# Loading x once, turning it on TensorE, and loading the first query block's panels fold by fold

## The chip, the cores and the metric

The kernel runs on all 8 cores of one Trainium2 chip. Each core computes 64 of the 512 tokens and every core loads all the weights for itself. The metric is the device time of the slowest core, in microseconds (us); lower is better.

## The reference: one decoder block

```python
p = x @ w_in                                     # x is (512, 1024), f32
h, bg, cg, q, k, v, gates = split(p)
y_conv = bg * conv3_causal(cg * h)
q, k = partial_rope(q, cos, sin), partial_rope(k, cos, sin)
a = softmax(q1 k1) - lam * softmax(q2 k2)        # 8 heads, two components of 64
y_attn = rmsnorm(a @ v) * (1 - lam_init)
merged = sig(g_conv) * (y_conv @ w_conv_out) + sig(g_attn) * (y_attn @ w_attn_out)
x = layernorm(ALPHA * x + merged @ w_o)
# expert stage, per token and head (8 heads)
qq = x @ w_pq; s = qq . sub_keys; top 16 of 128 on each side, top 16 of their 256 sums
u_sel, v_sel = u_tab[e_idx], v_tab[e_idx]        # 128 experts of 1024 f32 each per token
x = layernorm(ALPHA * x + sum(g * gelu(u_sel . x) * v_sel))
```

## The kernel before

A token's row of 1024 is held as two halves, so 64 tokens fill 128 partitions. The kernel has two stages.

**The mixers.** All matrices come through one ring in SBUF of 24 slots, each a panel of [128, 1024] f32 (512 KB). `ORDER` lists the panels, and SyncE (SP) loads them two at a time (a pair is 1 MB, 8 KB a row), except the first six, which come one by one. A pair is loaded into its slots once the two panels that it replaces have been used: TensorE (PE) counts used panels in the semaphore `ring.used`. SP is also held back at three other places, of which one matters here: ahead of `w_o`'s panels it loads the first part of the sub-keys, and waits there until the attention product is done (`ax_done`, L1012).

The keys of all 512 tokens are computed on every core, so x is needed whole. x comes twice. Four panels `x` hold its transpose, which the key products read: ScalarE (ACT) writes the rounded part `x_hi`, VectorE (DVE) the rest `x_lo`, and a key head is three passes of 8 matmuls (`x_hi` by `wk_hi`, `x_lo` by `wk_hi`, `x_hi` by `wk_lo`; GpSimd, POOL, writes `wk_lo`). For head 0 (L449 to L462) the passes are cut into pieces that follow the x panels as they land. Four panels `x_rows` hold x as rows; they come after the panels of c and feed `rows_hi` and `rows_lo`, the operands of the attention product at L568.

DVE goes from `x_lo` to the rotary tables (L779 to L761) and then rotates the key heads and the queries, while PE works through key heads 1 to 3, q, key heads 4 and 5; in the middle of key head 5 PE turns the queries (L283, `turn_queries`).

**The expert stage.** After the first layer norm, PE turns x1 (L1097) and computes the queries in four folds of 256 columns by two halves (`queries`, folds 0 and 1 from the panels `pq01`, folds 2 and 3 from `pq23`), scores them against the sub-keys, and DVE picks 16 experts per fold. POOL issues the gathers: 128 indirect DMAs of 512 KB each (L1053), fold by fold, first 16 rows of `u_tab` and then 16 of `v_tab`, at most 8 in flight. They land in the same ring. Gathers 8 to 15 wait for fold 1's queries (their slots hold `pq01`) and gathers 16 to 23 for fold 3's. DVE multiplies the u rows with x1 (L1255), PE adds the v rows up (L1129), and a last layer norm ends the kernel.

## Time and profile before

| what | us |
|---|---|
| median of the runs shown (411.75, 416.34, 442.48) | 416.34 |
| the profiled execution, device time | 415.22 |
| its span on the slowest core (core 6) | 413.4 |
| spans of the eight cores | 403.7 to 413.4 |
| bytes moved by one core | 128.53 MB |

The profiled execution was 1.1 us faster than the median of the runs shown, and its slowest core's span is 1.8 us shorter than its device time. Times below are microseconds from the start of the span. PE, PEld (weight loads), DVE, ACT and POOL are the engines, and "q" after an engine is its sequencer, which issues DMAs.

### The profile page before, as it was taken

The numbers are of one execution on the slowest core, as the hardware profiler recorded it, in microseconds if no ns is written. First come the engines' busy times: TensorE is split into PE (matmuls) and PEld (weight loads), VectorE is DVE, ScalarE is ACT, GpSimd is POOL, SyncE is SP. The second block draws the span as 40 slices with busy tenths as digits, with TensorE's granted clock in tenths as the row PEclk, the third lists the DMA queues.
The fourth block names the chain that finished last, engine by engine and source line by source line (L and its number), as shares of the span: only waits on it lengthen the run. The fifth ranks groups of instructions, "written<-read, shape, count | busy, mean of one in ns | idle before, by whom it ended". The sixth has DMA issues, their size and how long they took to land.

```text
span 413.4 us, 4446 instructions; the slowest of 8 cores (403.7 to 413.4 us)
## 1 busy us (share of the span) xinstructions
PE 282.3 (68%) x1660; PEld 157.2 (38%) x1660; DVE 209.4 (51%) x484; ACT 64.7 (16%) x108; POOL 173.2 (42%) x152
## 2 busy tenths in 40 slices
PE   7999989899999999985681096708540076300764
PEld 5685736422348875543340052404210032100431
DVE  1798997516310321237079985778037810387103
ACT  3433033152311220111023110010000000000100
POOL 3281340072000000005656877766467755576710
PEclk9999999999999999999685575957985579855698
DMA  7999999999999999998999999999999999999991
GB/s 163 319 332 339 331 329 336 341 335 332 299 276 344 334 301 315 350 364 268 289 331 321 323 295 322 312 331 321 318 322 323 328 317 321 317 326 326 310 328 48
DMA packets 29359, 128.53 MB, mean 311 GB/s; under 512 B 4097, under 2 KB 4745, under 8 KB 22554
## 3 DMA queue, kind: packets, MB, share of 16 engines
q0 software_dynamic: 18656, 67.15, 50.5%
q1 hardware_dynamic: 10384, 60.90, 44.8%
q10 hardware_dynamic: 298, 0.20, 0.3%
q8 instruction: 13, 0.21, 0.2%
q14 instruction: 8, 0.07, 0.1%
HBM read 127.98 MB, written 0.26 MB: 310 GB/s over the span
## 4 chain that ended last, share of the span: by engine, by line
DMA 36%; PE 32%; DVE 18%; issue 11%; POOL 2%; ACT 1%; SPq 0%; DVEq 0%; POOLq 0%
DMA ring<-in_v_tab,expert 18%; DMA ring<-in_u_tab,expert 9%; DMA ring<-in_panels 9%; PE proj L184 7%; PE scores L1129 6%; PE scores L568 5%; DVE ring L1255 4%; PE proj L487 4%; PE scores L462 3%; POOL ring L1053 2%; PE turn L493 2%; PE proj L585 2%; PE turn L283 1%; DVE kT L804 1%; DVE k_partner L799 1%
## 5 line engine op out<-in xcount | busy, mean ns | idle before, releaser
L1129 PE MATMUL scores<-ring,diagonal 128*64 128x256 f32 x512 | 82.0, 448 | 107.1 <-DVE diagonal L1266 83.8
L1053 POOL DMA_INDIRECT ring<-in_u_tab,expert x64 | 65.6, 1025 | 129.4 <-DVE expert L1240 94.3
L1255 DVE SCALAR_TENSOR_TENSOR ring<-ring,x_both 128x1024 f32<-128x1024 f32 x64 | 77.2, 1225 | 63.9 <-DMA ring<-in_u_tab,expert 61.8
L1129 PEld LDWEIGHTS scores<-ring,diagonal 128*64 128x64 f32 x512 | 41.3, 158 | 148.2 <-DVE diagonal L1266 86.0
L1053 POOL DMA_INDIRECT ring<-in_v_tab,expert x64 | 72.8, 1137 | 33.6 <-issue 16.8
L404 POOL TENSOR_TENSOR wk_lo<-ring,wk_hi 128x1024 fp32r<-128x1024 f32 x8 | 20.8, 2611 | 35.0 <-ACT wk_hi L646 34.9
L184 PE MATMUL proj<-ring,own 128*64 128x512 f32 x128 | 28.3, 595 | 0.0
L184 PE MATMUL proj<-ring,x1T 128*64 128x256 f32 x128 | 19.0, 452 | 6.6 <-DMA ring<-in_panels 6.3
L1181 ACT ACTIVATE weight<-dots 128x16 f32<-128x16 f32 x4 | 0.9, 216 | 136.3 <-DVE ring L1255 136.3
L415 POOL TENSOR_TENSOR rows_lo<-ring,rows_hi 128x1024 fp32r<-128x1024 f32 x4 | 9.5, 2397 | 23.9 <-ACT rows_hi L672 23.9
L487 PE MATMUL proj<-ring,own 128*64 128x512 f32 x64 | 15.5, 604 | 1.2 <-issue 1.2
L184 PEld LDWEIGHTS proj<-ring,x1T 128*64 128x64 f32 x128 | 10.3, 161 | 14.5 <-DMA ring<-in_panels 8.6
L184 PEld LDWEIGHTS proj<-ring,own 128*64 128x64 f32 x128 | 8.8, 137 | 17.5 <-issue 17.5
L462 PE MATMUL scores<-x_hi,wk_hi 128*128 128x512 f32 x48 | 12.9, 401 | 1.8 <-ACT x_hi L679 1.8
L462 PE MATMUL scores<-x_hi,wk_lo 128*128 128x512 f32 x48 | 12.6, 394 | 0.0
L462 PE MATMUL scores<-x_lo,wk_hi 128*128 128x512 f32 x48 | 12.6, 394 | 0.1
L232 DVE BATCH_NORM_STATS2 ln_stats<-scores 128x6 f32<-128x256 f32 x2 | 0.9, 432 | 23.0 <-PE scores L1129 23.0
L914 DVE TENSOR_TENSOR conv<-zT,conv_w 128x512 f32<-128x512 f32 x2 | 1.4, 692 | 19.1 <-ACT zT L729 19.0
L774 DVE TENSOR_TENSOR x_lo<-ring,x_hi 128x1024 fp32r<-128x1024 f32 x4 | 5.9, 1494 | 10.1 <-ACT x_hi L679 10.1
L462 PEld LDWEIGHTS scores<-x_hi,wk_hi 128*128 128x128 f32 x48 | 8.6, 188 | 5.3 <-issue 1.6
L646 ACT ACTIVATE wk_hi<-ring 128x1024 fp32r<-128x1024 f32 x8 | 8.4, 1056 | 12.8 <-DMA ring<-in_panels 11.0
L804 DVE TENSOR_TENSOR kT<-kT,k_partner 128x512 f32<-128x512 f32 x8 | 9.7, 1216 | 0.3
(237 smaller groups left out, 392.7 us busy)
## 6 DMA issues: line engine op xcount, KB each, us to landing
ring<-in_panels SPq DMA_DIRECT2D x53, 1024.0 KB, 23.1
ring<-in_panels SPq DMA_DIRECT2D x6, 512.0 KB, 10.3
ring<-in_u_tab,expert POOLq DMA_INDIRECT x64
ring<-in_v_tab,expert POOLq DMA_INDIRECT x64
sub_keys<-in_sub_keys_columns SPq DMA_DIRECT2D x1, 768.0 KB, 26.4
own<-in_own_columns SPq DMA_DIRECT2D x1, 256.0 KB, 17.4
mask<-in_mask SPq DMA_DIRECT2D x1, 256.0 KB, 28.0
x<-in_own_rows SPq DMA_DIRECT2D x1, 256.0 KB, 26.7
```

Of the source, the lines that this page charges most:

```text
L184: last = self.nc.tensor.matmul(out[OWN * half:OWN * half + OWN], left(c), panel[:, HALF * half + columns.start:HALF * half + columns.stop] ...
L404: self.nc.gpsimd.tensor_tensor(self.wk_lo[:, head % 2], ring.panel(pool, FIRST[f"k{head}"]), self.wk_hi[:, head % 2].bitcast(F32), ALU.sub ...
L415: self.nc.gpsimd.tensor_tensor(self.rows_lo[:, n], ring.panel(pool, FIRST["x_rows"] + n), self.rows_hi[:, n].bitcast(F32), ALU.subtract).t ...
L462: last = nc.tensor.matmul(out, by[:, P * c:P * c + P], x[:, c], start=(at == 0), stop=(at == len(order) - 1))
L487: nc.tensor.matmul(own[OWN * half:OWN * half + OWN], self.own[:, k + odd], panels[odd][:, HALF * half:HALF * half + HALF], start=(k + odd ...
L493: last = nc.tensor.matmul(halo[TILE * tile:TILE * tile + TILE], self.halo_tile[:, k + odd], panels[odd][:, HALF * half:HALF * half + HALF] ...
L568: last = nc.tensor.matmul(scores[:, c % 4], rows[:, tile, P * c:P * c + P], probs[:, tile], start=(n == 0), stop=(n == len(passes) - 1))
L646: nc.scalar.activation(self.wk_hi[:, head % 2], panel, ACT.Copy).then_inc(self.wk_hi_taken, 1)
L804: v_.tensor_tensor(self.kT[:, slot], self.kT[:, slot], self.k_partner[:], ALU.add).then_inc(self.k_ready, 1)
L1053: self.nc.gpsimd.indirect_dma_start(self.shared.ring.rows[:, self.slot(n)], None, self.a[("u_tab", "v_tab")[table]][0], bass.IndirectOffse ...
L1129: last = nc.tensor.matmul(self.sums[OWN * half:OWN * half + OWN, part], self.diagonal[:, fold % 2, k], rows[:, first:first + HALF // 2], s ...
L1255: v_.scalar_tensor_tensor(rows, rows, 1.0, self.x1_both[:], ALU.mult, ALU.mult, accum_out=self.dots[:, fold, k:k + 1]).then_inc(self.dotte ...
```

## The change

There are two parts.

**x comes once.** The four transposed panels `x` go, and `x_rows` move to the front of `ORDER`. Each row panel is turned on PE by eight transposes (`turn_x`) into two PSUM banks, from which ACT writes `x_hi` and DVE `x_lo`. Key head 0 (`first_key`) is done in two parts of 256 tokens. The identity, which the transposes need, is loaded first on ACT's queue. The row panels stay in their four slots until c has been used, where `bias(0, ...)` releases them, so the releases come in another order (`RELEASED`, `PAIR_SLOT`).

**pq01 by folds.** The four pairs of `pq01` are loaded as two DMAs each. The first four take the columns of fold 0 of each pair, in pieces of 1 KB, and the columns of fold 1 follow ahead of `pq23`; fold 1's queries wait for them (`second_fold`).

```diff
-ORDER = (["k0"] + ["x"] * TT + ["k1", "k2", "k3"] + ["q"] * DT + ["k4", "k5"] + ["b"] * DT + ["k6", "k7"] + ["h"] * DT + ["c"] * DT
-         + ["x_rows"] * TT + ["conv_gate"] * DT + ["attn_gate"] * DT + [f"v{h}" for h in range(HEADS)]
+ORDER = (["x_rows"] * TT + ["k0", "k1", "k2", "k3"] + ["q"] * DT + ["k4", "k5"] + ["b"] * DT + ["k6", "k7"] + ["h"] * DT + ["c"] * DT
+         + ["conv_gate"] * DT + ["attn_gate"] * DT + [f"v{h}" for h in range(HEADS)]
          + ["conv_out"] * DT + ["attn_out"] * DT + ["w_o"] * DT + ["pq01"] * DT + ["pq23"] * DT)
+EARLY_ORDER = (0, FIRST["k0"], 1, 2, 3, FIRST["k1"])
+RELEASED = [n for n in range(TT, FIRST["conv_gate"])] + list(range(TT)) + list(range(FIRST["conv_gate"], PANELS))
...
+        if FIRST["pq01"] <= 2 * pair < FIRST["pq23"]:
+            self.load_fold(sp, pair, 0, self.loaded[s])
+            return
+        if 2 * pair == FIRST["pq23"]:
+            for n, late in enumerate(self.second_fold):
+                self.load_fold(sp, FIRST["pq01"] // 2 + n, 1, late)
...
+        def turn_x(n):
+            panel = ring.panel(pe, FIRST["x_rows"] + n)
+            if n >= 2:
+                pe.wait_ge(self.x_lo_taken, n - 1)
+            for c in range(DT):
+                last = nc.tensor.transpose(self.x_bank(n)[:, c], panel[:, P * c:P * c + P], shared.identity[:])
+            last.then_inc(self.x_turned, 1)
+        def first_key(part, between={}):
+            tokens = slice(2 * P * part, 2 * P * part + 2 * P)
+            high, low = (by[:, 0] for by in (self.wk_hi, self.wk_lo))
+            pe.wait_ge(self.wk_hi_taken, 1)
+            pe.wait_ge(self.x_hi_taken, 2 * part + 2)
...
+        fill(12)
+        pe.wait_ge(self.identity_loaded, 16)
+        turn_x(0)
+        spread_positions()
+        fill(4)
+        turn_x(1)
+        fill(3)
+        first_key(0, {1: lambda: turn_x(2), 2: spread_lambdas})
+        turn_x(3)
+        fill(2)
+        first_key(1).then_inc(ring.used, 1)
...
         for n in range(TT):
-            nc.scalar.activation(self.x_hi[:, 2 * n:2 * n + 2].rearrange("p a n -> p (a n)"),
-                                 ring.panel(act, FIRST["x"] + n), ACT.Copy).then_inc(self.x_hi_taken, 1)
+            act.wait_ge(self.x_turned, n + 1)
+            nc.scalar.activation(self.x_hi[:, :, P * n:P * n + P], self.x_bank(n), ACT.Copy).then_inc(self.x_hi_taken, 1)
+            if n == 0:
+                wk_high(0)
...
             out = proj.wait_free(pe, f"pq{fold}")[:, 0:2 * P]
+            if fold == 1:
+                for loaded in ring.second_fold:
+                    pe.wait_ge(loaded, 16)
```

The first place is TensorE's start, up to the first pass of key head 1. In the kernel before, the last x panel is followed by three pieces of head 0 (two matmuls each), and the names `x_hi`, `x_lo`, `wk_hi`, `wk_lo` are the operands above:

```order
L462 MATMUL scores<-x_hi,wk_hi 128x512 x2
L428 MATMUL turn<-a_rows,ones 128x256
L462 MATMUL scores<-x_hi,wk_lo 128x512 x2
L462 MATMUL scores<-x_lo,wk_hi 128x512 x2
L462 MATMUL scores<-x_hi,wk_hi 128x512 x2
L462 MATMUL scores<-x_hi,wk_lo 128x512 x2
L462 MATMUL scores<-x_lo,wk_hi 128x512 x2
L462 MATMUL scores<-x_hi,wk_hi 128x512 x8
```

In the changed kernel L489 is a turn of one x panel, L523 a filling matmul, L453 the lambdas' row, L506 a pass of one part of head 0, and L480 the first pass of head 1:

```order
L506 MATMUL scores<-x_hi,wk_hi 128x256 x8
L489 MATMUL scores<-identity,ring 128x128 x8
L506 MATMUL scores<-x_hi,wk_lo 128x256 x8
L453 MATMUL turn<-a_rows,ones 128x256
L506 MATMUL scores<-x_lo,wk_hi 128x256 x8
L489 MATMUL proj<-identity,ring 128x128 x8
L523 MATMUL scores<-qT 128x256 x2
L506 MATMUL scores<-x_hi,wk_hi 128x256 x8
L506 MATMUL scores<-x_hi,wk_lo 128x256 x8
L506 MATMUL scores<-x_lo,wk_hi 128x256 x8
L480 MATMUL scores<-x_hi,wk_hi 128x512 x8
```

The turn of the last x panel now stands behind all of head 0's first part, and all three passes of the second part stand behind that turn.

The second place is SP's queue from the sub-keys to the end of the panels. Before:

```order
L1013 DMA sub_keys<-in_sub_keys_columns 128x512
L1014 DMA count<-in_count 128x16
L1015 DMA stack<-in_stack 128x64
L165 DMA ring<-in_panels 128x2048 x8
L1018 DMA sub_keys<-in_sub_keys_columns 128x1536
L165 DMA ring<-in_panels 128x2048 x4
```

In the changed kernel L185 loads one fold's columns of a pair:

```order
L1067 DMA sub_keys<-in_sub_keys_columns 128x512
L1068 DMA count<-in_count 128x16
L1069 DMA stack<-in_stack 128x64
L178 DMA ring<-in_panels 128x2048 x4
L185 DMA ring<-in_panels 128x4x256 x4
L1072 DMA sub_keys<-in_sub_keys_columns 128x1536
L185 DMA ring<-in_panels 128x4x256 x4
L178 DMA ring<-in_panels 128x2048 x4
```

Four of the eight whole pairs are now eight half loads, four on either side of the second part of the sub-keys.

## Rows read from the trace of the kernel before

**Rows 1.** Spans and mean granted TensorE clock of some cores.

```profile
core 1: 412.2 us, clock 0.845
...
core 5: 410.3 us, clock 0.851
core 6: 413.4 us, clock 0.848
core 7: 411.2 us, clock 0.847
```

**Rows 2.** The page's 40 slices of 10.3 us each, core 6.

```profile
PEclk9999999999999999999685575957985579855698
DMA  7999999999999999998999999999999999999991
GB/s 163 319 332 339 331 329 336 341 335 332 299 276 344 334 301 315 350 364 268 289 331 321 323 295 322 312 331 321 318 322 323 328 317 321 317 326 326 310 328 48
```

**Rows 3.** Stretches of core 6: busy by engine, PEclk, DMA share, GB/s.

```profile
54.00:178.00 124.00, 122.33 (x760) 66.80 (x760) 47.05 (x97) 31.62 (x56) 14.60 (x6) 1.00 0.99 327
...
188.00:193.00 5.00, 2.53 (x24) 1.42 (x20) 4.74 (x24) 0.39 (x1) 2.93 (x3) 1.00 0.65 233
...
265.00:407.00 142.00, 59.34 (x408) 30.08 (x406) 61.88 (x133) 4.81 (x8) 84.50 (x80) 0.74 0.97 314
```

**Rows 4.** Waits of core 6: total us, times, longest.

```profile
PE proj L184 <- DMA ring<-in_panels: 6.3, 3, 4.9
...
SPq L165 <- PE turn L493: 23.8, 8, 4.4
SPq L1013 <- PE scores L568: 15.1, 1, 15.1
```

**Rows 5.** Timeline of core 6's start: start, us, engine, line, operation [idle before].

```profile
1.47 5.13 PE L478 MATMUL turn<-qT 128*128 128x256 f32 x16 [1.47 <-DVE qT L765]
...
11.17 1.06 ACT L679 ACTIVATE x_hi<-ring 128x1024 fp32r<-128x1024 f32 x1 [0.90 <-DMA ring<-in_panels]
...
15.16 0.69 PE L428 MATMUL turn<-a_rows,ones 1*128 1x256 f32 x2
...
16.35 1.06 ACT L679 ACTIVATE x_hi<-ring 128x1024 fp32r<-128x1024 f32 x1 [2.08 <-DMA ring<-in_panels]
...
17.44 1.23 DVE L774 TENSOR_TENSOR x_lo<-ring,x_hi 128x1024 fp32r<-128x1024 f32 x1 [1.92 <-ACT x_hi L679]
...
18.73 0.73 PE L462 MATMUL scores<-x_lo,wk_hi 128*128 128x512 f32 x2
...
21.29 1.98 PE L462 MATMUL scores<-x_lo,wk_hi 128*128 128x512 f32 x8
```

**Rows 6.** Timeline of core 6: DVE in the tables, PE at the turn of the queries.

```profile
23.26 0.70 DVE L756 SCALAR_TENSOR_TENSOR trig<-scores_in 128x520 f32<-128x520 f32 x1
...
23.45 5.68 POOL L404 TENSOR_TENSOR wk_lo<-ring,wk_hi 128x1024 fp32r<-128x1024 f32 x2 [1.65 <-ACT wk_hi L646]
...
23.99 2.83 DVE L757 SCALAR_TENSOR_TENSOR trig<-scores_in,trig 128x520 f32<-128x520 f32 x1
...
53.98 0.66 PE L283 MATMUL turn<-identity,q_rows 128*128 128x128 f32 x4 [1.72 <-DVE q_rows L815]
```

**Rows 7.** Timeline of core 6: from the first queries to the first gather.

```profile
178.26 3.12 PE L184 MATMUL proj<-ring,x1T 128*64 128x256 f32 x24 [0.18 <-issue]
...
181.90 1.08 PE L184 MATMUL proj<-ring,x1T 128*64 128x256 f32 x8 [0.52 <-DMA ring<-in_panels]
...
184.97 1.09 PE L1104 MATMUL scores<-identity,x1T 128*128 128x128 f32 x8
...
186.10 1.08 ACT L1166 ACTIVATE x_both<-scores 128x512 f32<-128x512 f32 x2 [1.77 <-PE scores L1104]
...
189.38 1.02 POOL L1053 DMA_INDIRECT ring<-in_u_tab,expert  x1 [94.26 <-DVE expert L1240]
...
199.91 1.08 PE L184 MATMUL proj<-ring,x1T 128*64 128x256 f32 x8 [0.91 <-DMA ring<-in_panels]
```

**Rows 8.** Timeline of core 1: fold 0's queries, first gather.

```profile
179.32 3.67 PE L184 MATMUL proj<-ring,x1T 128*64 128x256 f32 x32 [0.18 <-issue]
...
189.37 1.02 POOL L1053 DMA_INDIRECT ring<-in_u_tab,expert  x1 [93.70 <-DVE expert L1240]
```

**Rows 9.** The page's DMA issues: KB each, us from issue to landing.

```profile
out<-x SPq DMA_DIRECT2D x1, 128.0 KB, 1.9
```

**Rows 10.** The chain that ended last, its last rows of PE.

```profile
406.62 0.68 PE scores L1129 x4
```

More of the change, by code:

```diff
@@ L74 @@
 KEY_SLOTS = 6
-EARLY = 1 + TT + 1
+EARLY = TT + 2
+EARLY_ORDER = (0, FIRST["k0"], 1, 2, 3, FIRST["k1"])
 WO_CHUNKS = (0, 1, 4, 5, 2, 3, 6, 7)
 X1_HALVES = (WO_CHUNKS[:DT // 2], WO_CHUNKS[DT // 2:])
-DONE = {name: PANELS - ORDER[::-1].index(name) for name in ORDER}
-DONE["k0"] = DONE["x"]
+RELEASED = [n for n in range(TT, FIRST["conv_gate"])] + list(range(TT)) + list(range(FIRST["conv_gate"], PANELS))
+DONE = {name: RELEASED.index(PANELS - 1 - ORDER[::-1].index(name)) + 1 for name in ORDER}
+PAIR_SLOT = list(range(PAIR_SLOTS))
+for released in RELEASED[:PANELS - SLOTS:2]:
+    PAIR_SLOT.append(PAIR_SLOT[released // 2])
+PAIR_LOADS = [PAIR_SLOT[:pair + 1].count(slot) - (2 * slot < EARLY) for pair, slot in enumerate(PAIR_SLOT)]
 BLOCKS = ["q", "k4", "k5", "b", "h", "c", "conv_gate", "attn_gate", "o",
@@ L171, in panel @@
         else:
-            slot, loads = n % SLOTS, n // SLOTS + 1
-            engine.wait_ge(self.loaded[slot // 2], 16 * (loads - 1 if slot < EARLY else loads))
-        return self.rows[:, n % SLOTS]
+            engine.wait_ge(self.loaded[slot], 16 * PAIR_LOADS[n // 2])
+        return self.rows[:, 2 * slot + n % 2]
     def folded(self, pe, out, left, first, release=True, columns=slice(0, HALF), chunks=range(DT), begin=True):
@@ L384, in sync @@
                   FIRST["pq23"] // 2: lambda: load_more_keys(sp)}
-        for pair in range(PANELS // 2):
+        for n in EARLY_ORDER:
+            ring.load_early(sp, n)
+        for pair in range(EARLY // 2, PANELS // 2):
             if pair in others:
@@ L393, in key_bank, with x_bank @@
         return self.shared.proj[f"k{head}"] if head in (4, 5) else self.shared.scores[:, head % 6]
+    def x_bank(self, n):
+        banks = self.shared.proj.banks[:, 0:2] if n % 2 else self.shared.scores[:, 2:4]
+        return banks.rearrange("p b n -> p (b n)").rearrange("p (c n) -> p c n", c=DT)
     def pool(self, pool):
@@ L456, in key @@
                     pe.wait_ge(self.wk_lo_taken, head + 1)
-                if head == 0 and n == 0:
-                    pe.wait_ge(self.x_hi_taken, c // 2 + 1)
-                if head == 0 and n == 2:
-                    pe.wait_ge(self.x_lo_taken, c // 2 + 1)
                 by, x = passes[n]
                 last = nc.tensor.matmul(out, by[:, P * c:P * c + P], x[:, c], start=(at == 0), stop=(at == len(order) - 1))
-            last.then_inc(ring.used, 1 + TT if head == 0 else 1)
+            last.then_inc(ring.used, 1)
+        def turn_x(n):
[10 more added lines that the diff above has]
+            pe.wait_ge(self.x_hi_taken, 2 * part + 2)
+            for n, (by, x) in enumerate(((high, self.x_hi), (low, self.x_hi), (high, self.x_lo))):
+                if n in between:
+                    between[n]()
+                if n == 1:
+                    pe.wait_ge(self.wk_lo_taken, 1)
+                elif n == 2:
+                    pe.wait_ge(self.x_lo_taken, 2 * part + 2)
+                for c in range(DT):
+                    last = nc.tensor.matmul(self.key_bank(0)[:, tokens], by[:, P * c:P * c + P], x[:, c, tokens],
+                                            start=(n == 0 and c == 0), stop=(n == 2 and c == DT - 1))
+            return last
         def own_block(name, left, biased=False):
```

40 lines of the change are left out of this document (19 added, 21 removed).

## The prediction, made before the changed kernel was run

> **What bounds the kernel now.** Start with the slices [rows 2]: the DMA engines are busy in tenths of 9 nearly everywhere, at 320 to 340 GB/s. That invites a short sum: four panels less are 2.1 MB, which at 327 GB/s [rows 3] is 6.4 us. Before believing it, look for who waits for the bytes. In the list of waits, PE waits for ring panels 6.3 us in all, in three pieces [rows 4], and all of them lie behind 178 us. Between 54 and 178 us PE is busy 122.33 of 124 us [rows 3]. So the mixers are bound by PE, with the DMA queue just keeping up. Ahead of that, the chain of waits goes from the last x panel (16.35) over ACT and DVE's rotary tables and rotations to the turn of the queries at 53.98, for which PE had waited 1.72 us [rows 5, 6]: at the start, DVE leads PE by that much and no more.
>
> The gathers start at 189.38 [rows 7] and the last product over a gathered row starts at 406.62 [rows 10], 217.2 us for 128 gathers of 0.524 MB. At the 314 GB/s of the late stretch [rows 3] 67.1 MB take 213.7 us. So from the first gather on the kernel is a DMA stream with about 3.5 us of slack in it, the first landing included, and 6.8 us of layer norm and store behind it. What decides is when that stream starts. And just there the DMA engines ran dry: between 188 and 193 us their share is 0.65 [rows 3]. The panels were nearly all there when the first gather was issued. The stream waits for the experts, these for x1, and x1 for PE. Bytes removed ahead of it are worth nothing unless PE or DVE start earlier.
>
> **Part 1: x once.** *The start.* The same sizes land in the same order, with x second, first, third, fourth, fifth as before, so I keep the landing times: the second x panel by 11.17, the last one by 16.35 [rows 5]. Now follow PE in the new order. The turn of the second panel ends at 12.3 (eight transposes take 1.09 us, L1104 [rows 7]); ACT's copy of two PSUM banks takes 1.08 us [rows 7], to 13.4. Head 0's first part then needs three passes of 8 matmuls of 256 columns. The trace has no such matmul. Passes of 512 columns go at 1.81 us per 8, 0.226 each (21.29 to the next pass at 23.10, 1.98 with the last one's end [rows 5]). Half of that, 0.9 us a pass, is the floor; all of it, 1.8 us, is the ceiling, if the 128 by 128 weight load sets the pace. I take 1.2 us, nearer to the floor, since the transposes, with the same load and 128 columns, go at 0.14 each. Then: pass to 14.6, turn of the third panel to 15.7, pass to 16.9, the lambdas' row (0.69 [rows 5]) to 17.6, pass to 18.8, turn of the fourth panel to 19.9, ACT to 21.0, three passes to 24.6. The fill hides behind ACT. Before, head 0 ended with the piece at 18.73, and head 1 began at 19.34. So PE is 5.3 us late, and 3.6 us of that is left when the 1.72 us of waiting at the turn of the queries is used up. DVE's `x_lo` of the last panel ends at 21.0 + 1.2 = 22.2 in place of 18.67 [rows 5]: 3.6 us late too. Both chains agree on **+3.5 us**. With the floor the PE side gives 1.8; with the ceiling, head 1 begins at 28.2 and the start costs 7.2.
>
> One thing could take a little back. L757 took 2.83 us beside POOL's subtraction while L756, before it, took 0.70 [rows 6]; such meetings cost DVE some 10 us up to the queries' turn, and where they fall now is luck. I count nothing for it, and 1 us either way in the range.
>
> *The rest.* The two pairs of `x_rows` between c and conv_gate go, and so do 2.1 MB of queue. What they give is limited at once: x's rows hold four of 24 slots until c is done, so each later panel waits for the same use as before. SP was waiting for PE's products in h and c 8 times, 23.8 us in all, and 15.1 us ahead of `w_o` for the attention product [rows 4]. The queue in front of the DMA engines was the cover. A shorter queue runs dry there instead of ahead of the gathers. `rows_hi` and `rows_lo` lie off the path before and after. **0 us.**
>
> **Part 2: pq01 by folds.** On core 6 fold 0's 32 matmul records run from 178.26 to 182.98 [rows 7], 4.72 us; on core 1, where nothing was missing, 3.67 [rows 8]. The change removes this wait: **-1.1 us** on core 6 and nothing on core 1. What is late next is x1 itself, whose time no panel sets. Fold 1's columns: SP can issue them once attn_out's first panels are used, and `w_o` and all of pq01 with the sub-keys are 9.4 MB behind 148.8 (SP's wait for `ax_done`, 3.5 us later), so they are in by about 180, 9 us ahead of fold 1's queries. **0 us** there.
>
> *The price of 1 KB pieces.* There are 4096 of them, 256 for each of 16 engines, for 4.2 MB. At the stream's 327 GB/s they take 12.8 us, no more than before: 50 ns each. The nearest row is the output's store, 128 KB in rows of 1 KB, 8 for each engine, landed 1.9 us after its issue [rows 9]. Even if its whole time were packets, that is 240 ns each, an end far too high; half of it, some 110 ns, is my upper bound, since the other store of the same size shared the time. Then pq01 takes 28 us. I take 50 ns, for most of 1.9 us must be the way there and back. The Trainium skill, page DMA: Bandwidth & Descriptors, section Specifications, puts the smallest transfer at full rate at 512 B. By that rule the pieces cost nothing extra, and no row here has 1 KB loads to test it on.
>
> *The stream.* What was left of the panels when it began is a little less: **-0.3 us**, between 0 and -2 (the 3.5 us of slack include the first landing).
>
> **Sum.** Core 6: +3.5 - 1.1 - 0.3 = +2.1, 415.5. Core 1 (412.2 [rows 1]): +3.5 - 0.3, 415.4. Core 7: 414.4; core 5: 413.5. The slowest core is 2.1 us later. The profiled execution would be 415.22 + 2.1 = 417.3; it was 1.1 below the median of the runs shown, so against that median the forecast is 416.34 + 2.1 = **418.4 us**. A measurement of this kernel can tell about 2%, 8.3 us, from no change. This is within it.
>
> **The rivals.**
>
> *Gain: the start costs little and the stream starts clean.* If the 256-column passes run at the floor and DVE meets POOL less often, the start costs 0.5 to 1.8 us. The last panel of pq23 was used at 199.91, 10 us behind the first gather [rows 7], so some DMA engines were still behind with panels while others idled; with 2.1 MB less all are free, and the stream's slack shrinks by 2 us. That gives 1.0 - 1.1 - 2 = -2.1: **414.2**, and 412.5 at its best. For it: 0.65 is a mean over 16 engines. Against: core 1's gathers started at the same time [rows 8] with no wait for pq01 and its span is only 1.2 us shorter.
>
> *Slower: the 1 KB pieces at 110 ns.* The queue is full from `w_o` on, so pq01's 15 us more fall wholly behind: fold 0's columns still come in time (they have 9 us of cover), fold 1's come at about 195, 6 us after they are needed, pq23 at about 209. Gathers 8 to 15 wait for fold 1's queries, and the stream loses what the panels still occupy, about 14 us: 418.4 + 14 = **432**. It passes the 2% bound from 70 ns a piece on (20 ns by 256 are 5 us more, against 6.3 between forecast and bound). Against: the 8 KB rows sit at 50 ns per KB because of the stream's rate, not because of a cost per row.
>
> *The clock at the start.* PE's granted clock stands at its full 2.4 GHz in the first 19 slices [rows 2], but the first sixteen records after idling took 5.13 us, 0.32 each [rows 5], well above the 0.14 of the transposes at 185. Transposes with small gaps between them are now a third of PE's start. If those between 11 and 25 us ran at 1.2 GHz, the four turns and six passes on the path take twice as long, 9 us more on PE; DVE's chain gets 5. Call it +5: **423**. The Trainium skill, page TensorE: Matmul & The Clock Gate, section Part 4: PE-mode transpose, says that a transpose does not count as work for the clock gate in the way a matmul does. By that rule this rival would hold; the rows of L1104 show transposes at full pace, but behind matmuls.
>
> *The change doesn't do what it says* only in this sense: 2.1 MB less are moved for certain, but the time of the loads may simply turn into SP's waits. That is the forecast itself.
>
> **How the numbers follow.** Forecast 0.57, with its own range 415 to 422; gain 0.26; clock 0.09; 1 KB pieces 0.04; 0.04 for a gain above 2% by something not seen, such as all eight cores drawing less at once. The range from **411.0 to 426.0** leaves out the last two and the far end of the clock's case. Faster by over 2% (below 408.0): 0.05. Slower by over 2% (above 424.7): 0.07. Within: 0.88.
>
> **What the changed profile would show.** Head 1's first pass at 24 to 25 us, not 19.3; the turn of the queries at 57 to 58; x1's turn at 180 to 181; fold 0's queries in 3.7 us without a wait for the ring; the first gather at 191 to 192 on core 6; from there to the last product 216 to 217 us. GB/s lower somewhere between 80 and 150 us, where the queue runs dry. A first gather before 189 would make the forecast wrong at the start; a span from the first gather of under 213 us would make it wrong at the stream; PE waiting for the ring in fold 1 would show the pieces' price.

## The result, and the profile after

The changed kernel takes **418.69 us**, the median of six runs from 417.76 to 419.4. The kernel before, on the same chip, has by now six runs with a median of 411.91; the 416.34 of the table above was the median of the first three. The ratio is **1.0147, with an interval from 1.0097 to 1.0197**, or +6.0 us (4.0 to 8.1). By the bound of 2% that is no change; still, the interval lies wholly on the side of a loss. The forecast was 418.4 us as a time and +2.1 us as a difference. The time came out nearly to the microsecond, the difference three times too small. Ratios are of executions in which neither half of the chip was held at a lower granted clock (the 442.48 us one is left out of them), while times in microseconds are medians of all runs, so that the two need not divide out.

The profiled execution took 418.58 us, against 415.22 before. First, the spans of the cores:

```profile
core 0: 415.3 us, clock 0.849
core 1: 410.6 us, clock 0.856
...
core 3: 414.6 us, clock 0.852
core 4: 416.8 us, clock 0.848
core 5: 412.6 us, clock 0.846
core 6: 414.7 us, clock 0.853
core 7: 412.9 us, clock 0.845
```

Set these beside [rows 1]. Core 1 lost nothing (412.2 before), although its first gather came 2.4 us later; the span of one core in one execution scatters by some microseconds. Core 6 lost 1.3 us, core 7 lost 1.7, core 5 lost 2.3. The large losses are on cores that [rows 1] left out: core 4 went from 406.0 to 416.8, core 3 from 403.7 to 414.6, core 0 from 408.7 to 415.3. The mean over eight cores went from 409.66 to 413.99: +4.3.

The page's 40 slices, now of 10.4 us each, core 4:

```profile
PEclk9999999999999999999865597657985578955698
DMA  7999999689999989999999999999999999999991
GB/s 154 353 329 341 323 338 327 223 281 311 317 293 331 338 248 297 311 320 306 281 322 334 265 301 326 342 318 357 313 336 328 315 298 332 319 289 337 307 328 46
```

Stretches of core 4: start and end, length, busy us of PE, PEld, DVE, ACT and POOL, then granted clock, DMA share and GB/s:

```profile
57.00:181.00 124.00, 122.54 (x761) 66.99 (x760) 49.00 (x103) 31.09 (x55) 15.81 (x6) 1.00 0.94 300
80.00:150.00 70.00, 68.80 (x382) 34.14 (x383) 22.27 (x41) 18.76 (x32) 10.40 (x4) 1.00 0.91 295
```

In the mixers PE is as busy as it was [rows 3], and the DMA queue moves 300 GB/s where it moved 327. The 2.1 MB that are no longer loaded show as thinner slices (223 and 281 at 73 to 94 us, 248 near 150) and not as an earlier anything. The granted clock is at its full 2.4 GHz through 19 slices, as before.

Now the start, on core 4. Read it from the top as a queue that PE works off in order; what matters is how few brackets there are:

```profile
9.40 1.04 PE L489 MATMUL scores<-identity,ring 128*128 128x128 f32 x8
...
11.42 1.99 PE L523 MATMUL scores<-qT 128*128 128x256 f32 x8
...
13.25 1.04 PE L489 MATMUL proj<-identity,ring 128*128 128x128 f32 x8
...
14.12 1.46 PE L523 MATMUL scores<-qT 128*128 128x256 f32 x6
...
15.49 1.19 PE L506 MATMUL scores<-x_hi,wk_hi 128*128 128x256 f32 x8
...
16.52 1.03 PE L489 MATMUL scores<-identity,ring 128*128 128x128 f32 x8
...
17.31 1.19 PE L506 MATMUL scores<-x_hi,wk_lo 128*128 128x256 f32 x8
...
20.12 1.03 PE L489 MATMUL proj<-identity,ring 128*128 128x128 f32 x8
...
21.19 1.02 ACT L732 ACTIVATE x_hi<-proj 128x1024 fp32r<-128x1024 f32 x1 [2.57 <-PE proj L489]
...
22.25 1.23 DVE L828 TENSOR_TENSOR x_lo<-proj,x_hi 128x1024 fp32r<-128x1024 f32 x1 [2.37 <-ACT x_hi L732]
22.36 1.19 PE L506 MATMUL scores<-x_hi,wk_hi 128*128 128x256 f32 x8 [0.34 <-ACT x_hi L732]
23.38 1.12 PE L506 MATMUL scores<-x_hi,wk_lo 128*128 128x256 f32 x8
24.34 1.12 PE L506 MATMUL scores<-x_lo,wk_hi 128*128 128x256 f32 x8
25.30 2.00 PE L480 MATMUL scores<-x_hi,wk_hi 128*128 128x512 f32 x8
...
57.95 0.62 PE L302 MATMUL turn<-identity,q_rows 128*128 128x128 f32 x4
...
181.32 0.41 PE L1154 MATMUL scores<-identity,x 128*128 128x128 f32 x2 [0.21 <-DVE x L281]
...
182.25 3.67 PE L203 MATMUL proj<-ring,x1T 128*64 128x256 f32 x32 [0.18 <-issue]
...
192.30 1.02 POOL L1107 DMA_INDIRECT ring<-in_u_tab,expert  x1 [98.86 <-DVE expert L1297]
...
408.74 0.44 PE L1186 MATMUL scores<-ring,diagonal 128*64 128x256 f32 x2 [0.18 <-DMA ring<-in_v_tab,expert]
```

From 9.40 us to head 1's first pass at 25.30 PE waits once, for 0.34 us. It never waits for a panel of x: the kernel's pace at the start is PE's own list of turns (L489), fills (L523) and passes (L506). The turn of the queries at 57.95 has no wait ahead of it either, where [rows 6] had 1.72 us. PE used to wait for DVE there; now DVE's rows are ready first, and PE is the late one.

The kernel before, its core 4, which the rows ahead of the prediction don't show:

```profile
core 4: 406.0 us, clock 0.846
...
13.62 1.06 ACT L679 ACTIVATE x_hi<-ring 128x1024 fp32r<-128x1024 f32 x1 [1.58 <-DMA ring<-in_panels]
...
16.73 1.98 PE L462 MATMUL scores<-x_hi,wk_hi 128*128 128x512 f32 x8
...
50.02 0.66 PE L283 MATMUL turn<-identity,q_rows 128*128 128x128 f32 x4 [0.49 <-DVE q_rows L815]
...
185.21 1.02 POOL L1053 DMA_INDIRECT ring<-in_u_tab,expert  x1 [93.65 <-DVE expert L1240]
```

Its last x panel was in 2.7 us earlier than core 6's (16.35 in [rows 5]), and everything behind it is earlier too: the first gather by 4.2 us against [rows 7]. Before, the eight cores' first gathers spread from 185.21 to 189.77, mean 187.66. After, they lie between 191.33 and 192.30, mean 191.80. The three latest cores lost 1.9 to 2.6 us, the two earliest 6.6 and 7.1, the other three 3.4 to 4.7. From the first gather to the end of the span it is 222.0 us before and 222.2 after, mean of eight. So of the +4.3 of the mean span +4.1 is the later first gather. x1's turn is 4.85 us later in the mean; 0.7 us of that is won back between it and the first gather (11.7 us before, 11.0 after), since PE no longer waits for a panel in fold 0.

This comparison rests on one trace of each kernel, and the one of before is a long one: the mean of its eight spans is 409.66 us, while those executions of the kernel before that enter the ratios on the chips of 1 to 4, of 5 and 6, and of 9 have 406.4, 407.5 and 406.6 in the mean (410.7 on the slower chip of 8). The changed kernel's six executions all lie between 413.5 and 414.5.

### The profile page after: what moved, and what is told of

Same layout as the page of the kernel before. It is cut to its first block, busy times and chain, and to the rows that moved or that the text cites. A ratio compares the mean times of both kernels' runs of the same rounds, so it can differ in the third digit from the quotient of the medians.

```text
span 416.8 us, 4593 instructions; the slowest of 8 cores (410.6 to 416.8 us)
## 1 busy us (share of the span) xinstructions
PE 287.3 (69%) x1732; PEld 165.5 (40%) x1732; DVE 209.3 (50%) x484; ACT 64.0 (15%) x108; POOL 175.2 (42%) x152
## 4 chain that ended last, share of the span: by engine, by line
PE 43%; DMA 30%; issue 14%; POOL 9%; DVE 2%; ACT 1%; POOLq 0%; DVEq 0%
DMA ring<-in_v_tab,expert 17%; DMA ring<-in_u_tab,expert 14%; PE proj L203 11%; POOL ring L1107 9%; PE scores L480 7%; PE scores L620 5%; PE proj L532 4%; PE scores L523 3%; PE proj L480 3%; PE turn L538 2%; PE proj L637 2%; PE scores L203 2%; PE scores L506 2%; PE turn L302 1%; PE scores L554 1%
## 5 line engine op out<-in xcount | busy, mean ns | idle before, releaser
L1186 PE MATMUL scores<-ring,diagonal 128*64 128x256 f32 x512 | 79.9, 446 | 105.7 <-DVE diagonal L1323 86.0
L1107 POOL DMA_INDIRECT ring<-in_v_tab,expert x64 | 75.1, 1173 | 33.7 <-issue 20.2
L440 POOL TENSOR_TENSOR rows_lo<-ring,rows_hi 128x1024 fp32r<-128x1024 f32 x4 | 10.4, 2638 | 17.4 <-ACT rows_hi L724 17.4
L203 PE MATMUL proj<-ring,x1T 128*64 128x256 f32 x128 | 16.2, 407 | 1.4 <-DMA ring<-in_panels 1.2
L523 PE MATMUL scores<-qT 128*128 128x256 f32 x42 | 12.6, 460 | 1.5 <-DVE qT L819 1.5
L1143 PE MATMUL scores<-sub_keys,pqT 128*64 128x128 f32 x32 | 3.9, 392 | 11.7 <-ACT pqT L1215 8.5
L857 DVE TENSOR_TENSOR kT<-kT,k_partner 128x512 f32<-128x512 f32 x8 | 11.8, 1476 | 0.3
L523 PEld LDWEIGHTS scores<-qT 128*128 128x128 f32 x42 | 9.5, 236 | 3.9 <-DVE qT L819 1.5
L480 PE MATMUL scores<-x_hi,wk_hi 128*128 128x512 f32 x40 | 10.1, 396 | 0.0
L480 PE MATMUL scores<-x_hi,wk_lo 128*128 128x512 f32 x40 | 9.9, 389 | 0.0
L480 PE MATMUL scores<-x_lo,wk_hi 128*128 128x512 f32 x40 | 9.9, 389 | 0.0
```

What stands on the lines that cost most here:

```text
L203: last = self.nc.tensor.matmul(out[OWN * half:OWN * half + OWN], left(c), panel[:, HALF * half + columns.start:HALF * half + columns.stop] ...
L440: self.nc.gpsimd.tensor_tensor(self.rows_lo[:, n], ring.panel(pool, FIRST["x_rows"] + n), self.rows_hi[:, n].bitcast(F32), ALU.subtract).t ...
L480: last = nc.tensor.matmul(out, by[:, P * c:P * c + P], x[:, c], start=(at == 0), stop=(at == len(order) - 1))
L523: nc.tensor.matmul(out[:, 0:2 * P], operand[:, 0:P], operand, start=True, stop=True)
L857: v_.tensor_tensor(self.kT[:, slot], self.kT[:, slot], self.k_partner[:], ALU.add).then_inc(self.k_ready, 1)
L1107: self.nc.gpsimd.indirect_dma_start(self.shared.ring.rows[:, self.slot(n)], None, self.a[("u_tab", "v_tab")[table]][0], bass.IndirectOffse ...
```

## Theories, and what would tell them apart

**A, the late TensorE:** what PE is late at head 1 is late at the first gather and at the end; bytes and pieces do nothing. **B, the folds:** the 1 KB pieces or the new order of pq01 cost part of it. **C, the bytes:** moving 2.1 MB less is worth something, so the start's true cost is larger than it seems. Each kernel below is given with its edit, the expectation as it stood before the run, and the outcome.

### 1. Shorter fills in the changed kernel

```diff
-        fill(12)
+        fill(8)
...
-        fill(4)
+        fill(1)
         turn_x(1)
-        fill(3)
+        fill(1)
...
         turn_x(3)
-        fill(2)
+        fill(1)
```

> The changed kernel with its filling matmuls cut from 12, 4, 3 and 2 to 8, 1, 2 and 1; nothing else. Theory A (TensorE's own queue up to key head 1 sets the start, and what is late there is late at the first gather and at the end): the first turn starts at 7.5 to 8.5 us instead of 9.4, head 1 at 22.9 to 23.9 instead of 25.3, the first gather at 189 to 190.5 instead of 191.9 in the mean of the cores, the time 1.5 to 2.5 us under the changed kernel's, a ratio to the kernel before of 1.009 to 1.011. Theory B (the end is set by bytes and by the 1 KB pieces, not by the start): the first gather moves or not, the time stays at a ratio of 1.0147. Theory C (the fills hold the clock up): head 1 no earlier than 25 us, as passes run slower.

(The third fill was cut to 1, where the expectation says 2.) Measured: 415.25 us, 1.0117 [1.0024, 1.0211] of the kernel before. Its core 4:

```profile
10.20 1.09 PE L489 MATMUL proj<-identity,ring 128*128 128x128 f32 x8
...
22.31 2.00 PE L480 MATMUL scores<-x_hi,wk_hi 128*128 128x512 f32 x8
...
189.30 1.01 POOL L1107 DMA_INDIRECT ring<-in_u_tab,expert  x1 [98.84 <-DVE expert L1297]
```

The second panel is turned 3.05 us earlier and head 1 begins 2.99 us earlier (22.31 against 25.30); the first gather is 3.00 us earlier. Over all cores it is 1.6 us at head 1 and 1.65 at the first gather, and the mean span falls from 413.99 to 410.71, more than the gather accounts for; but the two traces are from different chips. Against 4, which has the long fills and no folds, on the same chip, it is 1.8 us at the first gather and 2.05 in the mean span. So fills that stood in PE's queue ahead of work that was ready were part of the loss. The ratio's interval still overlaps the changed kernel's, so the gain is shown by the trace and not by the times.

Theory C of the expectation isn't wholly wrong either. From 9 to 27 us the changed kernel was granted 1.00 on all eight cores. Here cores 5 and 7 have 0.91: PE had waited 1.7 and 1.9 us for the second panel, and the granted clock then stood at 0.50 (1.2 GHz) from 12 to 15 us on core 7. Their second panel is turned 0.9 and 1.1 us later than core 4's, and their head 1 begins 1.9 and 2.1 us later.

### 2. Three passes moved behind the last turn as well

```diff
+        def turn_last():
+            turn_x(3)
+            spread_lambdas()
...
-        fill(3)
-        first_key(0, {1: lambda: turn_x(2), 2: spread_lambdas})
-        turn_x(3)
-        fill(2)
+        fill(0)
+        first_key(0, {1: lambda: turn_x(2), 2: turn_last})
+        fill(0)
```

(with `fill(8)` and `fill(1)` ahead, as in 1)

> The changed kernel with short fills (8, 1, 2, 0) and another order at the start: the turn of the last x panel and the lambdas' row stand ahead of the third pass of head 0's first part, so that this pass covers ACT's copy of the last panel. Theory A: head 1's first pass at 21.5 to 22.5 us (before 19.3, changed 25.3), the turn of the queries about 1 us later than before, the first gather 3 to 3.5 us earlier than in the changed kernel, the ratio to the kernel before 1.002 to 1.008. Theory B: still 1.0147.

Measured: 1.0127 [1.0024, 1.0231]; 1.002 to 1.008 was expected. The first gather is 2.3 us earlier than in the changed kernel, not 3 to 3.5. On five cores head 1 begins between 21.0 and 21.7 us, on core 2 at 23.0, on cores 4 and 7 at 25.4 and 24.7; the mean is 22.47. The interval is too wide to rank it against 1.

What holds cores 4 and 7 back is the clock more than x. Core 4, and below it a stretch of that core in the columns as above:

```profile
12.12 1.09 PE L489 MATMUL proj<-identity,ring 128*128 128x128 f32 x8 [1.98 <-DMA ring<-in_panels]
14.42 2.05 PE L506 MATMUL scores<-x_hi,wk_hi 128*128 128x256 f32 x8 [1.21 <-ACT x_hi L735]
16.27 1.91 PE L489 MATMUL scores<-identity,ring 128*128 128x128 f32 x8
...
13.50:19.50 6.00, 5.08 (x24) 5.11 (x24) 1.45 (x2) 1.80 (x2) 0.00 (x0) 0.50 1.04 394
```

PE waits 1.98 us for the second panel and 1.21 for ACT, and from 13.5 to 19.5 us it is granted 0.50, which is 1.2 GHz. A pass takes 1.85 us there and a turn 1.56, against 1.03 and 0.79 on core 0, which kept its full clock. Core 4's second panel is turned 1.1 us later than core 0's, its head 1 begins 3.7 us later; on core 7 it is 0.5 and 3.0. Core 2 fell to 0.50 for a shorter time. So with a short queue the start depends on the landings again, and a late landing now costs the clock as well. That the long fills hold the clock up is what these traces suggest; no run varies the fills alone on cores with equal landings.

### 3. The folds alone, twice

The kernel before, with pq01 issued by folds in 1 KB pieces, as in the change:

```diff
+        if FIRST["pq01"] <= 2 * pair < FIRST["pq23"]:
+            self.load_fold(sp, pair, 0, self.loaded[s])
+            return
+        if 2 * pair == FIRST["pq23"]:
+            for n, late in enumerate(self.second_fold):
+                self.load_fold(sp, FIRST["pq01"] // 2 + n, 1, late)
```

> The kernel before with part 2 alone: pq01 by folds, x loaded twice as before. Theory A: only the cores that waited for pq01 in fold 0 start their gathers earlier (0 to 2 us, 0.5 in the mean), 1 KB pieces cost nothing: ratio 0.997 to 1.001. Theory B1 (the 1 KB pieces are dear, 110 ns each): pq23 lands 5 us or more later, TensorE waits for the ring in fold 1, ratio 1.01 or more.

> e3_folds_alone once more, whose interval (0.998 to 1.012) was too wide, now beside its two relatives on one chip. Theory P: ratio 1.003 to 1.008. If the folds cost nothing: 0.997 to 1.002.

Measured: 1.005 [0.9983, 1.0118], and on a second chip 1.0021 [0.9989, 1.0053]. The trace of the first, core 0:

```profile
174.01 3.67 PE L198 MATMUL proj<-ring,x1T 128*64 128x256 f32 x32 [0.19 <-issue]
...
181.27 4.54 PE L198 MATMUL proj<-ring,x1T 128*64 128x256 f32 x40 [0.51 <-DMA ring<-in_panels]
...
184.06 1.01 POOL L1067 DMA_INDIRECT ring<-in_u_tab,expert  x1 [94.03 <-DVE expert L1257]
...
189.93 5.67 PE L198 MATMUL proj<-ring,x1T 128*64 128x256 f32 x24 [4.12 <-DMA ring<-in_panels]
```

Fold 0 runs in 3.67 us without the wait of [rows 7], on every core of both traces. The later folds wait for panels as they did before (4.86 us at 195.39 on core 6 there): all of PE's waits for panels in the queries are 3.7 us a core before, 1.9 and 3.1 in the two traces here. First gathers begin at 185.95 and 186.10 in the mean, 1.7 and 1.6 us earlier than in the trace of before. Only 0.7 us of this is the folds': from x1's turn to the first gather it is 11.7 us before and 11.0 here. The rest is there at x1's turn already, ahead of anything that the folds touch, in executions whose x landed 0.7 us earlier. The 0.7 us bought no time that can be seen: the second interval allows a gain of 0.1% at most and a loss of 0.5%, and 1.0021 lies between the two readings of its expectation. B as the explanation of the +6.0 us falls.

### 4. x once alone

The changed kernel without the two pieces of code on folds.

> The changed kernel with pq01 loaded whole, as before: part 1 alone. Theory A: the whole loss is part 1's: ratio 1.013 to 1.018, first gather at 191.5 to 193. Theory B1 (1 KB pieces): faster than the changed kernel, 1.000 to 1.008.

Measured: 417.94 us, 1.0137 [1.0058, 1.0216]. First gather 191.95 in the mean, against 191.80 with the folds. The loss is part 1's. Core 6, fold 0's queries with pq01 loaded whole:

```profile
181.81 3.67 PE L197 MATMUL proj<-ring,x1T 128*64 128x256 f32 x32 [0.18 <-issue]
```

There is no wait for the ring, and from x1's turn to the first gather it is 11.0 us on all cores, the same as with the folds. When PE is late its panels are there anyway, so on top of part 1 the folds win nothing.

### 5. The rows of x not loaded

```diff
-        sp.dma_start(self.rows[:, 2 * s:2 * s + 2], self.panels[pair]).then_inc(self.loaded[s], 16)
+        columns = slice(0, P if FIRST["x_rows"] <= 2 * pair < FIRST["x_rows"] + TT else D)
+        sp.dma_start(self.rows[:, 2 * s:2 * s + 2, columns], self.panels[pair][:, :, columns]).then_inc(self.loaded[s], 16)
```

> The kernel before, but of the four x_rows panels only the first 128 of 1024 columns are loaded; the rest of the slots keeps old data, so the attention product is computed from wrong rows (this part of the computation is left out). 1.84 MB less are moved at the same place of the queue, nothing else changes. Theory A (TensorE's chain sets the first gather, bytes ahead of it are worth nothing): first gather at 186 to 188.5 in the mean of the cores, the stream behind it within 1.5 us of 215, ratio 0.995 to 1.003. Rival (the kernel is bound by bytes throughout): 5.6 us less, ratio 0.984 to 0.990.

The kernel leaves out seven eighths of x's rows, so its attention product isn't the block's. Measured: 413.0 us, 1.0022 [0.9991, 1.0053]. Its core 0, columns as above:

```profile
54.00:178.00 124.00, 122.21 (x760) 66.81 (x760) 46.55 (x98) 31.36 (x56) 14.68 (x6) 1.00 0.96 319
...
188.00:193.00 5.00, 4.60 (x42) 2.75 (x38) 4.73 (x22) 0.74 (x2) 3.61 (x4) 1.00 0.47 151
```

PE is busy for the same 122.2 of 124 us as in [rows 3], and the DMA engines are idler ahead of the gathers, a share of 0.47. Bytes are worth nothing where nobody waits for them. C falls: 1.84 MB less gives no gain above 0.1%.

### 6. The kernel before, with TensorE late

```diff
-        keep_clock(scores[:, 3], idle, 3)
+        keep_clock(scores[:, 3], idle, 23)
```

> The kernel before with 20 more filling matmuls on TensorE ahead of key head 0, and nothing else: x still comes twice and is never turned. Theory A (what is late on TensorE at head 1 is late at the end, whatever made it late): head 1 at 23.5 to 25 us instead of 18.8 in the mean, the turn of the queries at 56.5 to 58, the first gather at 190.5 to 192.5, ratio 1.007 to 1.016, as the changed kernel. Rival (the changed kernel lost its time elsewhere: ring slots, turned x, 1 KB pieces): first gather and time as in the kernel before, ratio 0.997 to 1.004.

Measured: 418.01 us, **1.0146 [1.0101, 1.0191]**, the changed kernel's 1.0147 over again with none of its code. Core 0:

```profile
8.79 10.20 PE L478 MATMUL scores<-qT 128*128 128x256 f32 x46
18.64 0.81 PE L462 MATMUL scores<-x_hi,wk_hi 128*128 128x512 f32 x2
...
26.03 1.98 PE L462 MATMUL scores<-x_hi,wk_hi 128*128 128x512 f32 x8
...
58.66 0.60 PE L283 MATMUL turn<-identity,q_rows 128*128 128x128 f32 x4
...
192.96 1.02 POOL L1053 DMA_INDIRECT ring<-in_u_tab,expert  x1 [98.19 <-DVE expert L1240]
```

Idle fills hold PE until 18.64 us, head 1 begins at 26.03, the turn of the queries has no wait ahead of it, and the first gathers begin at 192.47 in the mean (+4.8), all between 191.77 and 193.22: late together, as after the change. Head 1 is at 25.52 in the mean (23.5 to 25 was expected), 0.7 us past the changed kernel's 24.79, and so is the first gather. Beside 5, which starts as before and was traced on the same chip, the first gather is 5.3 us later and the mean span 6.1 longer. This is the experiment that carries A: lateness of PE at the start is enough for the whole loss. DVE's start isn't moved here, while the change delays it too; it isn't needed for the loss.

### 7. A later turn of the queries, with and without the folds

```diff
-        key(5, {2 * DT: turn_queries})
+        key(5, {3 * DT - 1: turn_queries})
```

> The kernel before with pq01 by folds, and with the turn of the queries moved back behind 23 of key head 5's 24 matmuls instead of 16, so that TensorE doesn't wait 1 to 2 us for VectorE there. Theory A: the first gather comes 0.5 to 1.5 us earlier than in e3_folds_alone (186.0 in the mean) on cores that waited at the turn; ratio to the kernel before 0.993 to 1.002. Rival: the scores then wait for the turned queries instead, and nothing moves.

> The kernel before with the turn of the queries moved back behind 23 of key head 5's 24 matmuls, and no folds. It tells what made e7_later_query_turn slower (1.0069) although its first gather was early (186.1). If the later turn did it (theory T): ratio 1.004 to 1.010 again. If the fold loads did it (theory F: on some cores pq23 landed at 200 us and the stream was longer): no core with a long stream beyond the kernel before's 217 us, first gather at 186.5 to 187.5, ratio 0.995 to 1.001.

Measured: with the folds 414.76 us, 1.0069 [1.0044, 1.0095]; without them, on another chip, 0.9998 [0.997, 1.0027]. The later turn alone does nothing: the 1 us of waiting that it removes isn't worth anything that shows. With the folds 0.993 to 1.002 was expected, and a gather 0.5 to 1.5 us earlier than in 3; it is as early as in 3, 186.08 in the mean, and yet the kernel is slower. In its trace the cores part: cores 1 and 3 have spans of 400.2 and 400.3 us, cores 0, 2, 4 and 7 have 411.1 to 414.2. On core 4 the last panels come late:

```profile
195.19 1.95 PE L198 MATMUL proj<-ring,x1T 128*64 128x256 f32 x16 [3.73 <-issue]
200.33 1.97 PE L198 MATMUL proj<-ring,x1T 128*64 128x256 f32 x8 [3.19 <-DMA ring<-in_panels]
```

PE takes pq23's last panel at 200.33 there, 14 us after that core's first gather at 186.05. In the kernel before, core 6 took that panel at 199.91, 10.5 us after its first gather [rows 7]. An early start of the gathers on top of panels that are still under way is not an early end. Whether that is why 3's 0.7 us bought nothing isn't shown. Nor is a long stream on one core the folds' mark: core 4 here has 221.4 us from the first gather to the last product, but core 2 of the later turn alone has 219.7, where the expectation wanted none above 217. Over eight cores the stream here is no longer than before.

### 8. x once, at its best start, without the folds

The start of 2 without the folds.

> x once with the start of e2_late_passes (short fills, last turn ahead of the first part's third pass) and pq01 loaded whole: no 1 KB pieces. Theory A: first gather as in e2_late_passes, 188.5 to 190.5 in the mean, ratio 1.004 to 1.010. If the 1 KB pieces had a price, this is at least 2 us faster than e2_late_passes (1.0127).

Measured: 418.58 us on a chip where the kernel before took 416.26: 1.0068 [1.0045, 1.0092]. First gather 191.22 in the mean, where 188.5 to 190.5 was expected: cores 1 and 6 got x late, and after PE's wait of 4.74 us on core 1 the granted clock stood at 0.50 from 13 to 22 us (core 6: 14 to 22). Their head 1 began at 28.1 and 28.6 and their gathers at 195.06 and 195.66. The other six begin between 187.86 and 191.45. Four of these six had 0.91 from 9 to 27 us. This is the lowest ratio that x once reached, and it is still slower than before. The expectation would read the distance to 2 (1.0127) as a price of the pieces; 2's interval, from 1.0024, is too wide for that.

### 9. The pieces and the order apart

1 KB pieces in the old order, fold 1 right behind fold 0, and fold 0 waiting for both:

```diff
+        if FIRST["pq01"] <= 2 * pair < FIRST["pq23"]:
+            self.load_fold(sp, pair, 0, self.loaded[s])
+            self.load_fold(sp, pair, 1, self.second_fold[pair - FIRST["pq01"] // 2])
+            return
...
+        if FIRST["pq01"] <= n < FIRST["pq23"]:
+            engine.wait_ge(self.second_fold[(n - FIRST["pq01"]) // 2], 16)
```

> The kernel before with pq01 in 1 KB pieces but not in another order: each pair as its two fold loads, one behind the other, and fold 0 waits for both. It tells the pieces' price from the order's. Theory P (the 1 KB pieces slow the queue, on some cores to 250 GB/s, and pq23 lands late): pq23 lands at 196 us or later on several cores, ratio 1.003 to 1.010. Theory O (the order or nothing): as the kernel before, ratio 0.998 to 1.002.

The new order in pieces of 4 KB, the panels laid out by folds ahead of the launch:

```diff
+        sp.dma_start(self.rows[:, 2 * s + fold], self.panels[pair][:, fold]).then_inc(loaded, 16)
...
+                        slot = (FIRST["pq01"] + c) % SLOTS // 2 * 2 + fold
```

> The kernel before with pq01 by folds, but laid out so that a fold's columns of both panels of a pair are one piece of 4 KB a row: the order of part 2 without its small pieces. Theory P: no slower than the kernel before, first gather 186 to 187.5, ratio 0.994 to 1.001, and faster than e12_folds_alone_again. Theory O: the same as e12_folds_alone_again.

Measured: pieces alone 413.49 us, 1.0026 [0.9992, 1.0061]; order alone 413.94 us, 1.0039 [1.0002, 1.0076]; both (the second run of 3, same chip) 1.0021 [0.9989, 1.0053]. The three can't be told from each other, and the pieces can't be told from nothing; the order alone lies just clear of 1. So the expectation that 4 KB pieces would be faster than 3 isn't borne out. With 4 KB pieces PE still waits for the ring in the later folds, core 4 of that kernel:

```profile
183.45 3.67 PE L1090 MATMUL proj<-ring,x1T 128*64 128x256 f32 x32 [1.72 <-DMA ring<-in_panels]
...
194.18 3.63 PE L196 MATMUL proj<-ring,x1T 128*64 128x256 f32 x16 [6.19 <-DMA ring<-in_panels]
```

So small pieces aren't needed for these waits. They are 7.2 us a core in the mean here, 3.1 in the second trace of 3 and 3.7 before; why they are longest with the large pieces isn't shown.

### All runs in one table

First gather: mean start over eight cores in the profiled execution. Ratios are each against runs of the kernel before on the same chip.

| kernel | first gather, us | ratio | interval |
|---|---|---|---|
| before | 187.7 | 1 | |
| changed | 191.8 | 1.0147 | 1.0097 to 1.0197 |
| 1 shorter fills | 190.2 | 1.0117 | 1.0024 to 1.0211 |
| 2 passes later too | 189.5 | 1.0127 | 1.0024 to 1.0231 |
| 3 folds alone | 186.0, 186.1 | 1.005, 1.0021 | 0.9983 to 1.0118, 0.9989 to 1.0053 |
| 4 x once alone | 191.9 | 1.0137 | 1.0058 to 1.0216 |
| 5 rows of x not loaded | 187.1 | 1.0022 | 0.9991 to 1.0053 |
| 6 before, PE late | 192.5 | 1.0146 | 1.0101 to 1.0191 |
| 7 folds, later turn | 186.1 | 1.0069 | 1.0044 to 1.0095 |
| 7 later turn alone | 187.6 | 0.9998 | 0.997 to 1.0027 |
| 8 best x once, no folds | 191.2 | 1.0068 | 1.0045 to 1.0092 |
| 9 pieces alone | | 1.0026 | 0.9992 to 1.0061 |
| 9 order alone, 4 KB | 186.9 | 1.0039 | 1.0002 to 1.0076 |

In the profile of the pieces alone cores 2 to 5 have a mean granted clock of 0.79 to 0.80 and reach x1's turn 12 to 22 us late, so it gives no mean to set beside the others. Every kernel whose gathers begin past 189 us is slower. Those that begin earlier than before are no faster. No kernel here beats the one before.

## Why the prediction was right, and where it was not

**What bounds the kernel: right.** From the first gather to the end both kernels took 222 us, and a later start is a later end. Experiment 6 makes PE late and nothing else and gets the whole loss. That a start ahead of the kernel before's is an earlier end, no run shows.

**Bytes ahead of the stream at nothing: right**, by experiment 5, and by the slices: the queue ran thin at 73 to 94 us and near 150, where 80 to 150 was foretold; 295 GB/s in that stretch.

**The start at +3.5 us: the step that failed.** It was right on the core that it was worked out on. On core 6 the turn of the queries moved from 53.98 to 57.64 (+3.7, foretold 57 to 58), x1's turn came at 181.0 (foretold 180 to 181) and the first gather at 191.98 (foretold 191 to 192). Two errors inside it cancelled. The second panel's turn ended at 14.0 on core 6 (14.3 on core 4), not at 12.3: the prediction let it start on landing, while PE still had the position rows and four fills to work off, the fills alone 1.99 us from 11.42 on core 4. Against that, passes of 256 columns came every 0.96 to 1.02 us at the end of the chain, not every 1.2: near the floor of 0.9, and six of them some 1.1 us less. Each turn's eight transposes held PE 0.8 to 0.9 us where 1.09 was taken. "The fill hides behind ACT" held for the later fills and not for these; experiment 1 took 3 us out of core 4's start by shortening the fills.

What was wrong was to carry core 6's number to the others. The prediction read cores 1, 5, 6 and 7, all of which had x late. Cores 0 and 4 had it early. There the 1.72 us of slack ahead of the queries' turn weren't to be had (0.49 us on core 4, none on core 0), and head 1 fell from 16.73 to 25.30 on core 4, 8.6 us and not 5.3. PE's new queue is so long that it makes all cores equally late, whenever their x lands. Over eight cores the term is +4.85 us at x1's turn, and +4.1 at the first gather. It was mis-sized because it measured the new start, which is the same everywhere, against one old start, which isn't.

**Part 2 at -1.1 us on core 6 and 0 on core 1: right in size, wrong in its cause.** Fold 0's queries took 3.67 us without a wait, and on core 6 the first gather came 1.1 us closer to x1's turn; the mean shows 0.7. But experiments 4 and 6, without the folds, show the same 11.0 us from x1's turn to the first gather: a late PE finds its panels there. The prediction took off for the folds a wait that the late start had already removed. Measured alone, where the wait is there to be removed, the folds gave no time at all (0.9989 to 1.0053).

**The stream at -0.3 us:** measured +0.2 in the mean, from 222.0 to 222.2 us up to the end of the span. On core 4 it is 216.4 us from the first gather to the last product (foretold 216 to 217). A wrong sign, of a size that doesn't matter.

**The base.** The sum was put on 416.34 us, and this kernel's median is 411.91. Had the base been the later one, the forecast would have read 414.0 and been 4.7 us short. The time was met because a base 4.4 us too high and a difference 4.7 us too small happened to cancel; that is luck. The traces account for +4.3 us in the mean span, the runs say 4.0 to 8.1. The profiled execution of before was itself 3.3 us above its kernel's median, and its mean span 2 to 3 us above that of the same kernel on three other chips, which is more than the missing 1.7 us. So the trace that the prediction worked from understates the loss. Where that execution lost its time isn't recorded.

**Small slips in the sums.** The pieces would pass the 2% bound from 75 ns on, not 70 (20 ns by 256 are 5.1 us, and 6.3 are needed); half of 240 ns is 120, not 110. Neither moves the forecast.

**The rivals.** The *gain* fell: the start cost more, not less, and the stream took back nothing. The *1 KB pieces* at 110 ns fell: 4.2 MB of them cost at most 0.6%, and likely nothing. The Trainium skill, page DMA: Bandwidth & Descriptors, section Specifications, has transfers at full rate from 512 B up; experiment 9 agrees, with 1.0026 [0.9992, 1.0061]. The *clock* fell: the stretch from 0 to 27 us of core 4 was granted 1.00, which is 2.4 GHz, with 32 transposes in it. Of the kernels with x once it fell only in those with short fills, 1, 2 and 8, on cores whose PE had waited for x, to 1.2 GHz; the changed kernel's fills may be what kept it up. In the kernel before, core 1 was granted 0.91 from 9 to 27 us. The Trainium skill, page TensorE: Matmul & The Clock Gate, section Part 4: PE-mode transpose, says that transposes don't count as busy time in the way matmuls do; in the changed kernel they stood in groups of eight between groups of matmuls, and the granted clock doesn't show it.

**What stays open.** Whether the folds cost a few tenths of a per cent or nothing, and if so by what; why 7 is slower with the folds (1.0069) than the folds alone (1.0021) or the later turn alone (0.9998), on three different chips; why the 0.7 us by which the folds alone bring the gathers forward is not seen in the times; and how long fills may be before they cost more than the clock that they hold.

## What to carry to other kernels

An engine works off its queue in order, so fills, turns and passes that are issued ahead of a step are on that step's path even when its data is there. Write the new queue out as a sum of its own, with each wait as a maximum of "data there" and "queue empty", before saying what a fill hides behind. But look at the clock before cutting fills: with 11 of them in place of 21, two cores of experiment 1 waited for x and were then granted 1.2 GHz for a while, and with 9 of them, in 8, six cores were.

A change that makes all cores equally late has to be priced against the early cores too: read the step in question on every core, not on the slowest ones. And take the difference and the base apart, since a good time can hide a wrong difference. When two parts of a change remove the same wait, count it once.

Fewer bytes are a gain only where somebody waits for them. To test that beforehand, leave the bytes out, or make the suspected engine late on purpose, each by an edit of one line, as 5 and 6 do.

## What the runs showed of the hardware

- Groups of eight transposes of 128 by 128 in f32 hold PE for 0.79 to 0.97 us until the next group starts, and passes of 8 matmuls of 128 by 128 by 256 columns in fp32r come every 0.96 to 1.02 us, against 1.81 for 512 columns [rows 5]: close to proportional to the columns.
- The same loads from the same queue reach the cores at different times. In one execution ACT's copy of the last x panel began at 13.62 us on core 4 and at 16.35 on core 6, and the first gathers spread over 4.6 us. With PE's queue as the pacemaker the spread was 1.0 us.
- After PE had waited 1.98 us for a panel and, a turn later, 1.21 for ACT, its granted clock stood at 0.50 (1.2 GHz) for the six microseconds from 13.5 (core 4 of 2). Eight transposes then took 1.56 us and a pass of 256 columns 1.85, against 0.79 and 1.03 on core 0 of the same execution at 1.00.
- Loads in pieces of 1 KB, 4096 of them, could not be told from loads in rows of 8 KB (1.0026, interval 0.9992 to 1.0061).
- A late panel of pq23 was taken by PE 14 us behind the first gather on core 4 of 7 and 10.5 us behind it on core 6 of the kernel before. Cores of one execution had spans of 400.2 and 414.2 us side by side in 7.
